# Positions in parts of 512, 256 and 256, with the inverse of the next chunk interleaved with the state part of this one

## The edit

The window is cut into parts of 512, 256 and 256 positions. The first FFN, the k, v and beta projections, their norms and the short convolution run once per part, on that part's columns alone; the FFN of part 1 stands behind chunks 0 to 3, that of part 2 behind chunks 4 and 5, and `mid` behind chunks 6 and 7. The weights of the first FFN, k and v are loaded and split once for each part, so three times instead of twice. Convolutions keep a halo for each border between parts. A chunk's stages are listed as an inverse and a state part (tk, KS, tv, Rr, TR, Kv), and `stage_order` puts the state part of chunk c between the stages of the inverse of chunk c + 1, within a part. The inverse uses one PSUM bank of a group of heads, the state part the other.

```diff
+SPAN = (slice(0, HALF), slice(0, HALF // 2), slice(HALF // 2, HALF))
+PARTS = len(SPAN)
+PART_CHUNKS = (range(0, 4), range(4, 6), range(6, 8))
...
-STAGES = ("G", "tk", "kk", "KS") + tuple(f"{n}{l}" for l in range(1, 5) for n in ("xp", "up")) + (
-    "x5", "u5", "x6", "u6", "TR", "Kv")
-
-
-
-SLOW = {"kk": 2, "KS": 2, "TR": 2, "Kv": 2}
-CHUNK_WEIGHTS = (1.3, 1, 1, 0.8)
+INVERSE = ("G", "kk") + tuple(f"{n}{l}" for l in range(1, 5) for n in ("xp", "up")) + ("x5", "u5", "x6", "u6")
+STATE = ("tk", "KS", "tv", "Rr", "TR", "Kv")
+STATE_LAST = ("tk", "KS", "tv", "qk", "Rr", "qS", "TR", "Kv")
+STATE_BEFORE = {"tk": "G", "KS": "kk", "tv": "xp1", "Rr": "up1", "TR": "up2", "Kv": "up3"}
+
+
+def stage_order(chunks):
+
+    out = [(chunks[0], s) for s in INVERSE]
+    for c in chunks[:-1]:
+        for s in INVERSE:
+            out += [(c, t) for t in STATE if STATE_BEFORE[t] == s] + [(c + 1, s)]
+    return out + [(chunks[-1], s) for s in (STATE_LAST if chunks[-1] == 2 * NCH - 1 else STATE)]
+
+
+SLOW = {"kk": 2, "TR": 2, "Kv": 2}
...
-    for p in range(HALVES):
+    for p in range(PARTS):
...
-    fill = spread_over([(u, 0) for u in ffn[1]], range(NCH), {}, [1] * NCH)
-    fill.update(spread_over(mid[:-KEPT], range(NCH, 2 * NCH), SLOW, CHUNK_WEIGHTS))
+    fill = {}
+    for p in range(1, PARTS):
+        chunks = PART_CHUNKS[p - 1]
+        fill.update(spread_over([(u, 0) for u in ffn[p]], chunks, {}))
+    fill.update(spread_over(mid[:-KEPT], PART_CHUNKS[-1], SLOW))
...
-        bankc = {(g, n): aux[2 * g + n][:, 0:HG * B32].rearrange("p (h i) -> p h i", h=HG) for g in range(2) for n in range(2)}
-        bank64 = {(g, n): aux[2 * g + n][:, 0:HG * 2 * B32].rearrange("p (h i) -> p h i", h=HG)
-                  for g in range(2) for n in range(2)}
-        bankt = {g: aux[2 * g][:, HALF // 2:HALF // 2 + HG * B32].rearrange("p (h i) -> p h i", h=HG) for g in range(2)}
+
+        def heads_of(g, at, w):
+            return aux[2 * g + 1][:, at:at + HG * w].rearrange("p (h i) -> p h i", h=HG)
+        bank_x = [heads_of(g, 0, B32) for g in range(2)]
+        bank_u = [heads_of(g, HG * B32, B32) for g in range(2)]
+        bank_t = [heads_of(g, 2 * HG * B32, B32) for g in range(2)]
+        bank_x6 = [heads_of(g, 0, 2 * B32) for g in range(2)]
+        bank_u6 = [heads_of(g, 2 * HG * B32, 2 * B32) for g in range(2)]
...
+                    if u.p < PARTS - 1:
+                        TT(halo[u.p][:, e, 0:TAPS - 1], a[:, end], rstd[1][:, end], mult).then_inc(cv["halo"], 1)
                     if u.p:
-                        dve.wait_ge(pad, 2 + row - HEADS + 1)
-                        TT(src[:, 0:TAPS - 1], kept, ones[:, 0:TAPS - 1], mult).then_inc(pad, 1)
-                    else:
-                        TT(kept, a[:, n - TAPS + 1:n], rstd[1][:, n - TAPS + 1:n], mult).then_inc(pad, 1)
-                    TT(src[:, TAPS - 1:TAPS - 1 + n], a[:, :], rstd[1][:, :], mult).then_inc(cv["in"], 1)
+                        dve.wait_ge(cv["halo"], 2 * HEADS * (u.p - 1) + e + 1)
+                        TT(src[:, 0:TAPS - 1], halo[u.p - 1][:, e, 0:TAPS - 1], ones[:, 0:TAPS - 1], mult).then_inc(cv["pads"], 1)
+                    TT(src[:, TAPS - 1:TAPS - 1 + n], a[:, at], rstd[1][:, at], mult).then_inc(cv["in"], 1)
                     if u.p:
-                        dve.wait_ge(pad, 2 + 2 * HEADS + row - HEADS + 1)
+                        dve.wait_ge(cv["pads"], 2 * HEADS * (u.p - 1) + e + 1)
...
-                part = slice(HALF // 2 if u.kind == "q" else 0, HALF)
+                part = SPAN[u.p]
...
+                        if c:
+                            act.wait_ge(ds["TR"], dv(c - 1, g))
...
                     if s == "G":
+                        if c:
+                            pe.wait_ge(ds["T6"], dv(c - 1, g))
...
-                        if c == LAST:
-                            pe.wait_ge(l2["used"], L2_Q + NB)
-                            pe.wait_ge(ds["Kd"], dv(c, g))
-                            for hd in range(HG):
-                                last = MM(bank[g, 0][:, hd, :], k_(g, hd), qf[:, HG * g + hd, :], start=True, stop=True)
-                            last.then_inc(ds["qk"], 1)
+                    elif s == "qk":
+                        pe.wait_ge(l2["used"], L2_Q + NB)
+                        pe.wait_ge(ds["T6"], dv(c, g))
+                        for hd in range(HG):
+                            last = MM(bank[g, 1][:, hd, :], k_(g, hd), qf[:, HG * g + hd, :], start=True, stop=True)
+                        last.then_inc(ds["qk"], 1)
+                    elif s == "qS":
+                        pe.wait_ge(ds["AT"], g + 1)
+                        for hd in range(HG):
+                            last = MM(bank[g, 1][:, hd, :], qf[:, HG * g + hd, :], B("S")[:, hd, :], start=True, stop=True)
+                        last.then_inc(ds["qS"], 1)
                     elif s == "KS":
-                        if c == LAST:
-                            pe.wait_ge(ds["AT"], g + 1)
                         pe.wait_ge(ds["Kd"], dv(c, g))
                         for hd in range(HG):
                             last = MM(bank[g, 0][:, hd, :], k_(g, hd), B("S")[:, hd, :], start=True, stop=True)
                         last.then_inc(ds["KS"], 1)
...
-            ffn_piece(ffn[1][0])
-            for c in range(NCH):
-                for s in STAGES:
+            for p in range(1, PARTS):
+                ffn_piece(ffn[p][0])
+                for c, s in stage_order(PART_CHUNKS[p - 1]):
                     stage(c, s)
                     for u, _s in fill[c, s]:
-                        if u is not ffn[1][0]:
+                        if u is not ffn[p][0]:
                             ffn_piece(u)
-            kv_pieces(1)
+                kv_pieces(p)
             mid_piece(*mid[0])
-            for c in range(NCH, 2 * NCH):
-                for s in STAGES:
-                    stage(c, s)
-                    for u, part in fill[c, s]:
-                        if (u, part) != mid[0]:
-                            mid_piece(u, part)
+            for c, s in stage_order(PART_CHUNKS[-1]):
+                stage(c, s)
+                for u, part in fill[c, s]:
+                    if (u, part) != mid[0]:
+                        mid_piece(u, part)
```

More of the change, by code:

```diff
@@ L97, in make_plan @@
         names.insert(2, ("ab", 0))
-        names += [("v", h) for h in range(HEADS if p == 0 else HEADS - LATE)]
+        names += [("v", h) for h in range(HEADS if p < PARTS - 1 else HEADS - LATE)]
         for kind, after in (("abT", 1), ("cum", 2)) + ((("xs", 1), ("xd", 3)) if p == 0 else ()):
@@ L110, in bare @@
         out += [(plan.unit(kind, 0, b), None) for b in range(NB)]
-    mid += [(plan.unit("v", 1, hd, 0, [DT]), 0) for hd in range(HEADS - LATE, HEADS)]
+    mid += [(plan.unit("v", PARTS - 1, hd, 0, [DT]), 0) for hd in range(HEADS - LATE, HEADS)]
     bare(mid, "hT")
-    mid += [(plan.unit("q", 1, hd, 0, [DT]), 0) for hd in range(HEADS)]
+    mid += [(plan.unit("q", PARTS - 1, hd, 0, [DT]), 0) for hd in range(HEADS)]
     blocks(mid, "gv", NB)
@@ L132, in cost, with spread_over @@
     return {"k": 4, "v": 4, "gate": 4, "up": 4, "down": 4, "q": 2}.get(u.kind, 1 if s is not None else 0.4)
-def spread_over(pieces, chunks, stages, chunk_weights):
-    places = [(c, s) for c in chunks for s in STAGES]
-    weights = [w * stages.get(s[:2], 1) for w in chunk_weights for s in STAGES]
+def spread_over(pieces, chunks, slow):
+    places = stage_order(chunks)
+    weights = [slow.get(s, 1) for _c, s in places]
     out, done, took, reached = {}, 0, 0.0, 0.0
@@ L235, in build @@
         dn_w = new("dn_w", [P, P])
-        halo = new("halo", [P, 2 * HEADS, 4])
+        halo = [new(f"halo{p}", [P, 2 * HEADS, 4]) for p in range(PARTS - 1)]
         col = [new(f"col{n}", [P, 8]) for n in range(6)]
@@ L292, in build @@
         ff = {n: sem(f"ffn_{n}") for n in ("gate", "silu", "up", "prod", "hi", "ready", "down")}
-        cv = {n: sem(f"conv_{n}") for n in ("in", "step", "done", "silu")}
+        cv = {n: sem(f"conv_{n}") for n in ("in", "step", "done", "silu", "halo", "pads")}
         l2 = {n: sem(f"l2_{n}") for n in ("sq", "sum", "ln", "inv", "used")}
@@ L316, in build, with in_aux @@
         PROJ = ("gv", "gu", "go", "ga", "gb")
+        def in_aux(i):
+            return (0, 1, None, 2, 3)[i]
         def ffi(u):
@@ L324, in build @@
         late = {u for u, _s in mid if u in conv_index}
-        Q_SILU = conv_index[U["q", 1, 0, 0]]
+        Q_SILU = conv_index[U["q", PARTS - 1, 0, 0]]
         def bank_read(u):
@@ L346, in bank_read, with chunks_of, small, part_of @@
                     "wo": tl["h2"], "gu2": tl["hid"], "dn2": tl["h3"]}[k], u.i + 1
-        L2_Q = 2 * HEADS
+        L2_Q = PARTS * HEADS
+        NORM_SPAN = (SPAN[0], SPAN[0], SPAN[0], SPAN[1], SPAN[2])
+        NORM_RSTD = (0, 1, 0, 1, 1)
+        MIX_NORM = (1, 3, 4)
+        def chunks_of(cols):
+            return slice(cols.start // C, cols.stop // C)
```

(94 more changed lines are left out.)

193 lines of the change are left out of this document (105 added, 88 removed).

## The program it belongs to

```python
def hybrid_mixer(h, ...):
    proj = n @ w_in
    qkv = silu(causal_depthwise_conv(qkv, conv_w))
    q, k = l2norm(q), l2norm(k)
    o = gated_delta_rule_chunked(q, k, v, beta, log_alpha)
    o = rmsnorm(o, dn_norm_w) * silu(g_out)
    y_a = o @ dn_w_o
    sg = spatial_gating(gelu(gm_u), gelu(gm_v), ...)
    merged = sigmoid(gate_a) * y_a + sigmoid(gate_b) * (sg @ gm_w_o)
    return merged @ w_out

# the delta rule, chunk by chunk: A is lower triangular, S is the state
u_w = triangular_solve(A, [v * beta, k * beta * exp(g)])
v_new = u - w @ S
o = q_dec @ S + (qk * decay) @ v_new
S = S * g_last + k_dec.T @ v_new

h = h + 0.5 * swiglu_ffn(rmsnorm(h), ffn1...)
h = h + hybrid_mixer(h, ...)
h = h + 0.5 * swiglu_ffn(rmsnorm(h), ffn2...)
return rmsnorm(h)
```

## Baseline

| | before |
|---|---|
| time, median of 3 runs | 1492.85 us (1491.71 to 1495.91) |
| profiled execution, its own time | 1497.13 us |
| its span on the slowest core (core 2) | 1495.0 us |
| spans of the eight cores | 1473.0 to 1495.0 us |
| TensorE busy | 1382.1 us (92%) |
| weight loads of TensorE (overlap it) | 1126.3 us (75%) |
| VectorE, ScalarE, GpSimd busy | 800.7, 652.6, 240.9 us |
| HBM read | 165.58 MB |
| chain that ended last: TensorE, VectorE, ScalarE | 81%, 8%, 6% |

### One profiled run, no edit

One profiled execution on the slowest core, in us unless ns is written; L12 is line 12 of the kernel. 1 busy time (PEld: TensorE's weight loads), 2 busy tenths in 40 slices (PEclk: granted clock), 3 DMA queues, 4 the chain that ended last, 5 costly groups with the idle time before them and its releaser, 6 DMA issues.

```text
span 1495.0 us, 25771 instructions; the slowest of 8 cores (1473.0 to 1495.0 us)
## 1 busy us (share of the span) xinstructions
PE 1382.1 (92%) x10938; PEld 1126.3 (75%) x10938; DVE 800.7 (54%) x1269; ACT 652.6 (44%) x982; POOL 240.9 (16%) x134
## 2 busy tenths in 40 slices
PE   4999999999999899999999999999779868987997
PEld 3888888888787777887887887777668556765786
DVE  4443444345676843444453355568735263417897
ACT  5232232123476524314422422546434655555786
POOL 1000000000573000000000000134123574640000
PEclk9999999999999999999999999999979787988999
DMA  4433333332522232232222221222113343439896
GB/s 140 115 97 96 99 99 99 99 91 79 162 71 85 73 84 71 71 85 72 71 86 72 72 77 54 83 77 85 57 46 126 114 156 112 144 115 301 288 328 236
DMA packets 47345, 167.76 MB, mean 112 GB/s; under 512 B 5280, under 2 KB 5424, under 8 KB 47232
## 3 DMA queue, kind: packets, MB, share of 16 engines
q1 hardware_dynamic: 45648, 161.04, 35.3%
q0 software_dynamic: 1296, 4.56, 1.1%
q10 hardware_dynamic: 288, 0.52, 0.1%
HBM read 165.58 MB, written 0.52 MB: 111 GB/s over the span
## 4 chain that ended last, share of the span: by engine, by line
PE 81%; DVE 8%; ACT 6%; issue 2%; DMA 1%; POOL 1%; POOLq 0%; SPq 0%; DVEq 0%; ACTq 0%
PE acc L1249 21%; PE acc L1250 20%; PE acc L1251 20%; PE acc L1269 4%; PE acc L1271 3%; PE acc L1270 3%; ACT w_hi L530 2%; PE aux L1406 2%; DVE dn_TTc L1007 1%; DVE w_lo L813 1%; PE aux L1396 1%; PE aux L1448 1%; ACT dn_TT L650 1%; PE aux L1356 1%; PE aux L1299 1%
## 5 line engine op out<-in xcount | busy, mean ns | idle before, releaser
L530 ACT ACTIVATE w_hi<-w_raw 128x1024 fp32r<-128x1024 f32 (+2 forms) x308 | 320.2, 1045 | 655.5 <-PE acc L1251 569.1
L1249 PE MATMUL acc<-xh,w_hi 128*128 128x512 f32 (+2 forms) x1040 | 415.9, 400 | 25.6 <-DVE w_lo L813 13.1
L1250 PE MATMUL acc<-xl,w_hi 128*128 128x512 f32 (+2 forms) x1040 | 404.1, 389 | 0.0
L1251 PE MATMUL acc<-xh,w_lo 128*128 128x512 f32 (+2 forms) x1040 | 403.8, 388 | 0.0
L503 POOL TENSOR_TENSOR w_lo<-w_raw,w_hi 128x1024 fp32r<-128x1024 f32 (+1 forms) x90 | 212.6, 2370 | 1102.9 <-ACT w_hi L530 1102.6
L813 DVE TENSOR_TENSOR w_lo<-w_raw,w_hi 128x1024 fp32r<-128x1024 f32 (+1 forms) x218 | 259.0, 1201 | 67.7 <-ACT w_hi L530 66.5
L1249 PEld LDWEIGHTS acc<-xh,w_hi 128*128 128x128 f32 (+1 forms) x1040 | 198.9, 191 | 72.3 <-issue 19.1
L1250 PEld LDWEIGHTS acc<-xl,w_hi 128*128 128x128 f32 (+1 forms) x1040 | 199.0, 191 | 40.1 <-issue 2.8
L1251 PEld LDWEIGHTS acc<-xh,w_lo 128*128 128x128 f32 (+1 forms) x1040 | 198.6, 191 | 40.6
L1249 PE MATMUL acc<-hh,w_hi 128*128 128x512 f32 x352 | 140.8, 400 | 0.0
L1250 PE MATMUL acc<-hl,w_hi 128*128 128x512 f32 x352 | 138.6, 394 | 0.0
(11 more groups left out here) (287 smaller groups left out, 1696.8 us busy)
## 6 DMA issues: line engine op xcount, KB each, us to landing
w_raw<-in_w_gate SPq DMA_DIRECT2D x44, 512.0 KB, 3.9
w_raw<-in_w_up SPq DMA_DIRECT2D x44, 512.0 KB, 3.9
w_raw<-in_w_gu SPq DMA_DIRECT2D x44, 512.0 KB, 8.3
w_raw<-in_w_mix SPq DMA_DIRECT2D x40, 512.0 KB, 3.8
w_raw<-in_w_down SPq DMA_DIRECT2D x32, 512.0 KB, 4.1
w_raw<-in_w_dn SPq DMA_DIRECT2D x22, 512.0 KB, 12.3
w_raw<-in_w_k SPq DMA_DIRECT2D x16, 512.0 KB, 3.9
w_raw<-in_w_v SPq DMA_DIRECT2D x16, 512.0 KB, 3.8
```

The costliest lines, as they stand in the source:

```text
L530: A(his[b][:, 0:w], raws[r][:, 0:w], ACT.Copy).then_inc(w_hi_done, 1)
L1249: MM(o, hi[:, k, :], a[:, k, part], start=(k == 0), stop=False)
L1250: MM(o, hi[:, k, :], z_[:, k, part], start=False, stop=False)
L1251: last = MM(o, lo[:, k, :], a[:, k, part], start=False, stop=(k == kt - 1))
```

## On the chip

The kernel now needs 4.6% more time.

The changed kernel takes 1561.8 us (median) against 1494.4 us for the kernel before: a ratio of 1.0456, 95% interval 1.0430 to 1.0481, so 68 us slower. One run in four of each kernel fell in a slow state of the chip, about 3% longer, and the ratio leaves these out (1561.1 against 1492.9 us). The profiled execution took 1562.45 us, with a span of 1560.6 us on core 0. TensorE is busy for 1415.4 us, VectorE 930.3 us, ScalarE 767.6 us and GpSimd 282.9 us; HBM reads rose from 165.6 to 208.8 MB.

What follows compares the result with a forecast made beforehand. TensorE was taken to limit the first delta stretch and be held up in the second by gaps and a lower clock. 46 us saved against 56 spent (32 + 20 + 4) gave about 10 us slower: 1502 us, range 1474 to 1528.

Steps and rivals of the forecast that it cites:

- the saving: Second delta stretch: two chunks instead of four and interleaved state steps cut the loss from about 71 to 25 us, minus 46.
- the k and v stretch: The k and v stretch of 102 us becomes two of about 65 us; with late v units 8 us shorter, plus 20.
- the FFN's 1,584 pairs: First FFN, second 512 positions: two 256-column matmuls cost 0.24 us against 0.227 us for one of 512, 21 us.
- the extra openings and the halved filler: Delta stretches: the four early chunks get half as much filler per step, and two more stage openings come, plus 4 us.
- a larger saving: Second delta stretch comes close to its TensorE work, loss 8 us, not 25; with gapless k and v stretches, about 1478 us.
- the 8 us of late v: The three late v units shrink by 8 us, counted within the plus 20 for k and v.
- the first matmuls of more units: First FFN: some 0.08 us at each of 136 unit starts adds 11 us.

## Review

### Why the prediction had the direction right and the size wrong

I forecast slower, at 1502 us (range 1474 to 1528), as 46 us saved against 56 us spent. The saving was to come in the last delta stretch (chunks 4 to 7 before, 6 and 7 after), whose steps have the position-wise projections, `mid`, as filler. The kernel took 1561.8 us, 68 us more than before. The spans of the two profiled executions differ by 66 us: TensorE was busy 33 us longer (1382.1 to 1415.4 us) and had 32 us more of gaps. The forecast sum of 10 us misses these 66 us by 56: by 21 in the saving, by 17 where the first FFN fills the delta steps, by 15 in the k and v stretches, and by 3 at both ends.

**The main cause of the 68 us is the cut into parts.** With the parts of 512, 256 and 256 alone, in the old order of stages, the kernel took 1542.7 us (1.0331 of before). The interleaved order alone, on two parts of 512, took 1506.8 us (1.0097). Together 50 + 14 = 64 of 68 us; with about 3 us either way on each figure, nothing clear of noise belongs to the two acting together.

**The largest piece of that is the narrow matmuls: 35 us by themselves, about 25 of them as TensorE's own time for them.** With nothing changed but the second half's matmuls issued as two runs of 256 columns on the same weights, the kernel took 1527.7 us (1.0233). A 512-column matmul starts every 0.227 us, a 256-column one every 0.12 us, so two halves cost 0.24 us, 13 ns more than the whole, on a path where TensorE is busy for 97% of the stretch; for 1,990 pairs that is 26 us. In that run the FFN and the k and v stretches grew by 25 us together, by the median of the eight cores. Another 12 us came in the last delta stretch, where only three units are narrow; why, and whether the changed kernel pays them too, stays open. The Trainium skill, "TensorE: Matmul & The Clock Gate", section "Wait — 56ns, not 53.3ns?", gives the distance of back-to-back matmuls as columns over 2.4 GHz plus about 2.5 ns; by its figure I would estimate 2.5 us per thousand pairs, 5 us for the 1,990 pairs here. The trace does not agree: the surplus of a pair is 13 ns (2 x 120 less 227), with a weight load in front of every matmul, and the measurement decides. The prediction had this term right: it put 21 us on the FFN's 1,584 pairs, from rows at both widths, and in the run with narrow matmuls alone the FFN stretch grew by 20.2 us.

**One step that failed was the extra openings and the halved filler, put at 4 us.** In the stretches where the FFN fills the delta steps, TensorE's gaps rose from 11.7 us to 21.3 + 11.8 us: 21 us. Behind chunks 0 to 3 a unit of filler now lasts about 2.9 us instead of 5.4 us, and waits on the chain from TensorE to VectorE or ScalarE and back show through; with the old order the gaps there were 19.6 us, nearly the same. Behind chunks 4 and 5 as many units stand behind half as many steps, and the old order left only 0.95 us of gaps. So some 12 of the 21 us are the order's and 9 the parts'. The order also kept TensorE busy 11 us longer in these two stretches (530.9 us, against 519.8 us for the same parts in the old order), at a granted clock of 0.94 and 0.98 against 0.96 and 1.00 (slowest cores). Many of the gaps lie where a part opens with an inverse beside which no state part runs. Windows of the kernel after, the openings of the first and the second of these stretches:

```profile
501.40:541.00 39.60, 31.91 (x628) 30.29 (x626) 24.43 (x56) 14.17 (x24) 0.00 (x0) 0.87 0.30 87
541.00:580.00 39.00, 33.85 (x388) 32.63 (x381) 16.54 (x29) 20.89 (x50) 0.00 (x0) 0.87 0.33 103
894.60:930.00 35.40, 30.02 (x404) 29.09 (x405) 23.73 (x52) 15.62 (x26) 0.00 (x0) 0.90 0.40 128
```

These hold 12.8 of the 21.3 us and 5.4 of the 11.8 us; that the openings cause them is not shown, since no run changed them alone. None of TensorE's listed waits in the two stretches is for a weight, so the third load and split of the FFN's weights (HBM reads rose from 165.6 to 208.8 MB) did not hold it up there.

**Another was the k and v stretch, put at two of 65 us, with no working for the 65.** It became 77.6 and 61.6 us, with gaps of 13.7 and 9.4 us in place of 4.3 us, and it is the parts that do it: in the old order the two took 78.8 and 61.7 us. Here TensorE does wait for split weights. Its waits in the stretch before, and in the two after:

```profile
PE acc L1249 <- DVE dn_S L1048: 1.0, 1, 1.0
```

```profile
PE acc L1312 <- POOL w_lo L545: 6.1, 2, 4.3
PE acc L1312 <- DVE w_lo L866: 3.5, 1, 3.5
PE acc L1312 <- POOL w_lo L545: 6.1, 2, 4.5
```

That is 15.7 us of waits for low parts where there were none. The other engines' work does not halve with the columns. VectorE was busy 68.7 us in one stretch before and 62.3 + 51.1 us in two after (the first of the two also has the three v units that stood in the last delta stretch before). The groups of VectorE by form, the kernel before and the kernel after (busy us, mean ns, idle before):

```profile
L916 DVE SCALAR_TENSOR_TENSOR acc<-conv_in,vecs,acc 128x512 f32<-128x512 f32 x26 | 19.7, 756 | 0.9
```

```profile
L976 DVE SCALAR_TENSOR_TENSOR acc<-conv_in,vecs,acc 128x256 f32<-128x256 f32 x30 | 14.7, 490 | 1.1
```

Half the columns take 65% of the time. ScalarE pays its table loads (ACT_TABLE_LOAD) again, at 1.28 us each at both widths: 12 in the one stretch before, 13 + 11 in the two after. The Trainium skill, "ScalarE: Activation LUTs", section "What ACT_TABLE_LOAD costs", states about 1283 ns for the load, and the trace agrees (1283 ns). The table loads sit in front of the weight splits, as the timeline after shows around TensorE's longest gap in the first k and v stretch:

```profile
847.01 1.28 ACT L635 ACT_TABLE_LOAD   x1
848.30 0.51 ACT L635 ACTIVATE ab_t<-ab_t,consts 64x256 f32<-64x256 f32 x1
848.72 1.04 ACT L572 ACTIVATE w_hi<-w_raw 128x1024 fp32r<-128x1024 f32 x1
...
849.84 2.34 POOL L545 TENSOR_TENSOR w_lo<-w_raw,w_hi 128x1024 fp32r<-128x1024 f32 x1 [5.96 <-ACT w_hi L572]
...
852.23 0.39 PE L1312 MATMUL acc<-xh,w_hi 128*128 128x256 f32 x1 [4.29 <-POOL w_lo L545]
```

GpSimd idles 5.96 us for ScalarE's high part, which stands behind the beta and decay functions and their tables; then TensorE idles 4.29 us for GpSimd. At 512 columns a unit lasts 5.4 us, and the same detour left no such wait; at 256 columns a unit lasts 2.9 us and does not cover it.

**The step with the largest miss was the saving, put at 46 us.** The last delta stretch shrank by 80.5 us, but about 47 us of that is the two chunks that moved (an estimate; the FFN stretches of the run with the parts alone show 49 us more TensorE time than that of the run with narrow matmuls alone) and 8 us (estimated too) the three v units in it, which now have half the columns there, so about 25 us were saved, and 19 us by the medians of the eight cores. The gaps there went from 50.6 to 39.6 us and the granted clock from 0.84 to 0.94 on the slowest cores. The prediction let 25 us be lost to gaps and clock together; the gaps alone are 39.6 us. It took the waits inside the inverse for the loss, and GpSimd's splits only for a bar to a larger saving. TensorE's waits for dn_Xc, a small tile of the inverse, did fall from 15.8 to 3.3 us; but two chunks instead of four bring them to 9.4 us in the old order already. And the projections, now nearly twice as dense behind each step, wait 25.7 us for GpSimd's low parts (1.4 us before, and 23.3 us with the parts alone, so this too comes with the parts). With those computed by VectorE the kernel took 1557.6 us, not clear of the changed kernel's time: the wait fell to 15.2 us, and the delta steps, which share VectorE, waited longer.

The order in itself saved nothing on two parts of 512: gaps of 62.1 against 50.6 us in that stretch, with waits for dn_Xc down from 15.8 to 3.2 us and the longest of those for dn_Tc, another small tile, up from 9.5 to 19.7 us in sum. With the filler weighted toward the opening inverse it came out even with the kernel before (ratio 1.0011, interval 0.9990 to 1.0032). The kernel before had filler weighted toward its chunk 4, which the change dropped; so the 14 us hang on the spread of filler, and the gain of the order, with the filler weighted, is nothing measurable.

The terms as measured: -25 us in the last stretch (forecast -46), +53 us in the FFN stretches without the moved chunks (forecast 32 + 4), +35 us in k and v less the 8 us of late v (forecast 20), +3 us at both ends (forecast 0). The sum, 66 us, is the difference of the two profiled spans (1560.6 less 1495.0). Of the 53 us, 20 are the narrow pairs and 21 the gaps; the 12 left hold the first matmuls of more units (forecast 11 us) and the lower clock, which no run separates.

### What to carry to other kernels

Cutting the columns of a TensorE-bound kernel to get finer filler has a price that rows at both widths give beforehand: here two halves cost 0.24 us against 0.227 us for the whole, on every matmul, and whatever has a fixed part on the other engines (vector operations, table loads, norms, openings) is paid again. Before crediting an interleaving with the waits it removes, ask what waits next: the filler is the same amount, so it stands denser, and its supply or the steps without a partner take over. A change of order and a change of the filler's weights are two changes; on this kernel the second alone moved 0.9% (1.0097 to 1.0011 of the kernel before).

### What was not expected of the hardware

A matmul of 256 columns cost 0.12 us and one of 512 columns 0.227 us wherever they were read at a granted clock of 1.00, the level of 2.4 GHz (256 columns: in the kernels before and after and in the runs with the parts alone and the narrow matmuls alone), with or without extra loads and splits beside it. So the surplus of 13 ns per pair is TensorE's own; each matmul comes with a weight load (190 to 199 ns each on average, run beside the matmuls), and no run tells how much of the surplus is the load's. A GpSimd subtraction of 128x1024 elements took 2.39 us and VectorE's 1.22 us, yet changing one for the other in `mid` moved the kernel from 1.0456 to 1.0438 of the kernel before, which is within the intervals: in VectorE's queue, among the delta steps, the wait for the low parts only fell from 25.7 to 15.2 us.
